# The last stage's two loads per tile issued alternately on the software queue, each tile with its own count

### What is the reference?

```python
x = _layer_norm(ALPHA * x + gate1 * mix, ln1_w[l], ln1_b[l])
u2 = _layer_norm(x) * (1.0 + scale2) + shift2
y = _hier_moe(u2.reshape(B * S, D), w_group[l], b_group[l], w_router[l], b_router[l],
              w1[l], w3[l], w2[l]).reshape(B, S, D)      # y = first choice + second choice
x = _layer_norm(ALPHA * x + gate2 * y, ln2_w[l], ln2_b[l])
```

### What does the change do?

GpSimd now issues, for each tile in turn, the adding load of the first choice and a plain load of the second choice, both on the software queue. The first six tiles are issued at once; from then on GpSimd takes the root of tile n - 6 and waits for the add of tile n - 6 before it issues tile n. The count of the first choice is one for each tile (six semaphores in turn, reused from earlier loads, which leave them at 16), no longer one for four tiles. SyncE no longer loads second choices: it only stores outputs, in order. The loads of the norm's weight and bias are issued three units earlier, and VectorE waits for the scaled weight only ahead of its first use instead of ahead of the first add.

```diff
--- before.py
+++ after.py
@@ -294,7 +294,7 @@
 
         d_cp, cp_from = d_xf[3], 16
         d_u2, d_w, d_g, d_y = sems("d_u2", 2), sems("d_w", NSLOT), sems("d_g", 2 * NUG), sems("d_y", 4)
-        d_ln2, d_acc, d_yb, d_out = sem("d_ln2"), sems("d_acc", NT // 4), sems("d_yb", 6), sems("d_out", 6)
+        d_ln2, d_acc, d_yb, d_out = sem("d_ln2"), d_win + d_ada[0:1], sems("d_yb", 6), sems("d_out", 6)
 
         mm_ada, mm_xT, mm_p, mm_band, mm_wp, mm_kq, mm_perm = (sem(n) for n in ("mm_ada", "mm_xT", "mm_p", "mm_band", "mm_wp", "mm_kq", "mm_perm"))
         mm_v, mm_sc, mm_kT, mm_kv, mm_g, mm_out, mm_roT = (sem(n) for n in ("mm_v", "mm_sc", "mm_kT", "mm_kv", "mm_g", "mm_out", "mm_roT"))
@@ -1288,7 +1288,8 @@
             st3 = lambda n, i: stat[:, 192 + n * 4 + i:193 + n * 4 + i]
 
             def f_add(n):
-                dve.wait_ge(d_acc[n // 4], 64)
+
+                dve.wait_ge(d_acc[n % 6], 16 + 16 * (n // 6 + 1))
                 dve.wait_ge(d_yb[n % 6], 16 * (n // 6 + 1))
                 dve.scalar_tensor_tensor(out=acc[n], in0=yb_[n % 6], scalar=1.0, in1=acc[n], op0=ALU.mult, op1=ALU.add, accum_out=st3(n, 0)).then_inc(v_add, 1)
                 dve.wait_ge(v_add, n + 1)
@@ -1296,6 +1297,8 @@
 
             def f_in(n):
                 dve.wait_ge(a_q3, n + 1)
+                if n == 0:
+                    dve.wait_ge(a_ln2w, 1)
                 ln_sums(192 + n * 4, 0, NT + n, LN_EPS / (ALPHA * ALPHA))
                 if n >= 6:
                     dve.wait_ge(d_out[n % 6], 16 * (n // 6))
@@ -1306,7 +1309,6 @@
                 dve.wait_ge(v_p2, NT + n + 1)
                 dve.scalar_tensor_tensor(out=ot[n % 6], in0=ot[n % 6], scalar=st3(n, 3), in1=ln2b_b, op0=ALU.mult, op1=ALU.add).then_inc(v_o, 1)
 
-            dve.wait_ge(a_ln2w, 1)
             for n in range(NT):
                 f_add(n)
                 if n:
@@ -1516,8 +1518,12 @@
             for i in range(4):
                 pool.wait_ge(d_y[i], 16 * len(range(i, 2 * NU, 4)))
             for n in range(NT):
-                pool.dma_start(out=acc[n], in_=ytok[n * 128:(n + 1) * 128, :], accum_op=ALU.add).then_inc(d_acc[n // 4], 16)
-            for n in range(NT):
+                if n >= 6:
+                    root(192 + (n - 6) * 4, 0, NT + n - 6)
+                    pool.wait_ge(v_add, n - 5)
+                pool.dma_start(out=acc[n], in_=ytok[n * 128:(n + 1) * 128, :], accum_op=ALU.add).then_inc(d_acc[n % 6], 16)
+                pool.dma_start(out=yb_[n % 6], in_=ytok[T + n * 128:T + (n + 1) * 128, :]).then_inc(d_yb[n % 6], 16)
+            for n in range(NT - 6, NT):
                 root(192 + n * 4, 0, NT + n)
 
 
@@ -1552,20 +1558,11 @@
                 sp.dma_start(out=xin2[t % 2], in_=x[t * 128:(t + 1) * 128, :]).then_inc(d_x[t % 2], 16)
             sp.wait_ge(mm_o, NT)
             sp.dma_start(out=trif, in_=c_tri).then_inc(d_tri, 16)
-            sp.wait_ge(mm_y, 2 * NU)
+
+            sp.wait_ge(mm_y, 2 * (NU - 3) + 2)
             sp.dma_start(out=ln2w_b, in_=ln2w.partition_broadcast(128)).then_inc(d_ln2, 16)
             sp.dma_start(out=ln2b_b, in_=ln2b.partition_broadcast(128)).then_inc(d_ln2, 16)
-            for i in range(4):
-                sp.wait_ge(d_y[i], 16 * len(range(i, 2 * NU, 4)))
-            for n in range(NT):
-                if n >= 6:
-                    sp.wait_ge(v_add, n - 5)
-                sp.dma_start(out=yb_[n % 6], in_=ytok[T + n * 128:T + (n + 1) * 128, :]).then_inc(d_yb[n % 6], 16)
-                if n >= 3:
-                    m = n - 3
-                    sp.wait_ge(v_o, m + 1)
-                    sp.dma_start(out=out[m * 128:(m + 1) * 128, :], in_=ot[m % 6]).then_inc(d_out[m % 6], 16)
-            for m in range(NT - 3, NT):
+            for m in range(NT):
                 sp.wait_ge(v_o, m + 1)
                 sp.dma_start(out=out[m * 128:(m + 1) * 128, :], in_=ot[m % 6]).then_inc(d_out[m % 6], 16)
             for i in range(6):
```

### Where does the old version spend its time?

The page is one execution under the profiler, slowest core; times in us unless marked ns, Lnnn a source line. Parts: engine busy times, 40 slices in busy tenths (PEclk is TensorE's granted clock), DMA queues, the critical chain, the costliest instruction groups (busy, mean ns, idle before and its releaser), DMA issues.

```text
span 1137.3 us, 16511 instructions; the slowest of 8 cores (1074.7 to 1137.3 us)
## 1 busy us (share of the span) xinstructions
PE 733.4 (64%) x5308; PEld 500.9 (44%) x5308; DVE 582.8 (51%) x1111; ACT 299.2 (26%) x470; POOL 460.2 (40%) x476
## 2 busy tenths in 40 slices
PE   0246987889955975796434977888778779880000
PEld 0223554545522543464333655665555556560000
DVE  4144364575836675688462434434343344460777
ACT  2324635545312332233000211211111121110222
POOL 3212554552211133233245445556465556535222
PEclk9988988989986876787577888989898889895555
DMA  9996058699992126975403599999999998519984
GB/s 174 194 196 131 20 125 136 94 122 131 111 120 102 38 56 112 184 149 104 66 0 72 103 225 267 254 261 194 197 192 210 218 196 150 109 31 218 257 283 163
DMA packets 47570, 169.58 MB, mean 149 GB/s; under 512 B 19450, under 2 KB 20218, under 8 KB 39936
## 3 DMA queue, kind: packets, MB, share of 16 engines
q0 software_dynamic: 36544, 133.39, 63.2%
q1 hardware_dynamic: 10944, 35.14, 9.6%
HBM read 263.46 MB, written 74.45 MB: 297 GB/s over the span
## 4 chain that ended last, share of the span: by engine, by line
PE 31%; DMA 29%; DVE 16%; issue 11%; POOL 7%; ACT 3%; another core or an unknown queue 1%; DVEq 1%; POOLq 0%; SPq 0%; ACTq 0%
DMA ytok<-M 10%; DMA M<-u2d,M 7%; PE pp L373 6%; PE pp L643 6%; DMA M<-w_ada 5%; PE pp L383 4%; DMA M<-ytok 4%; DMA M<-x 2%; PE pp L549 2%; PE pp L656 2%; POOL RC L1337 2%; PE pp L629 2%; DVE M L1269 2%; PE pp L567 2%; DVE M L1293 1%
## 5 line engine op out<-in xcount | busy, mean ns | idle before, releaser
L643 PE MATMUL pp<-M 128*128 128x256 bf16 x1504 | 198.4, 295 | 5.2 <-issue 3.9
L643 PEld LDWEIGHTS pp<-M 128*128 128x128 bf16 x1504 | 157.1, 106 | 38.1 <-issue 9.5
L1337 POOL TENSOR_TENSOR RC<-RC 128x1 f32<-128x1 f32 x64 | 73.6, 1150 | 230.7 <-DVE RC L896 229.6
L1513 POOL DMA_INDIRECT ytok<-M x94 | 95.0, 1011 | 165.2 <-DVE M L1269 140.8
L1269 DVE SCALAR_TENSOR_TENSOR M<-pp,M,G 128x1024 f32<-128x1024 f32 x94 | 116.8, 1279 | 69.0 <-DMA ytok<-M 61.8
L629 PE MATMUL pp<-RC,M 128*128 128x128 bf16 x752 | 63.9, 245 | 74.5 <-DMA M<-u2d,M 56.6
L835 ACT ACTIVATE M<-pp 128x1024 bf16<-128x1024 bf16 x47 | 48.1, 1024 | 238.2 <-PE pp L629 203.7
L1284 DVE TENSOR_TENSOR M<-pp,M 128x512 bf16<-128x512 f32 x47 | 32.5, 690 | 152.8 <-remote 82.9
L1498 POOL DMA_INDIRECT M<-u2d,M x94 | 96.7, 1028 | 32.5 <-issue 25.1
L373 PE MATMUL pp<-M 128*128 128x512 bf16 x384 | 101.4, 415 | 3.2 <-ACT M L693 3.2
L629 PEld LDWEIGHTS pp<-RC,M 128*128 128x128 bf16 x752 | 54.3, 110 | 92.7 <-issue 87.2
(11 more groups left out here) (202 smaller groups left out, 1206.8 us busy)
## 6 DMA issues: line engine op xcount, KB each, us to landing
M<-w POOLq DMA_DIRECT2D x24, 1536.0 KB
M<-x SPq DMA_DIRECT2D x26, 512.0 KB, 4.4
M<-w_ada POOLq DMA_DIRECT2D x12, 1024.0 KB, 22.7
wbf<-w POOLq DMA_DIRECT2D x8, 1536.0 KB, 34.6
M<-wbf POOLq DMA_DIRECT2D x8, 1536.0 KB
M<-ytok SPq DMA_DIRECT2D x16, 512.0 KB, 6.8
M<-ytok POOLq DMA_DIRECT2D x16, 512.0 KB, 25.7
out<-M SPq DMA_DIRECT2D x16, 512.0 KB, 3.1
```

What stands on the lines that cost most here:

```text
L643: q = pe.matmul(pb(2 + a)[:, fc * 256:(fc + 1) * 256], lhsT=ws[sl][:, k, fc * 128:(fc + 1) * 128], rhs=uTg[s % 2][:, k, :], start=(k == 0) ...
L1337: pool.tensor_tensor(out=stat[:, c0 + 3:c0 + 4], in0=stat[:, c0 + 3:c0 + 4], in1=negh[:, 0:1], op=ALU.pow).then_inc(g_rs[kind], 1)
L1513: pool.indirect_dma_start(out=ytok, out_offset=bass.IndirectOffsetOnAxis(ap=sidx[:, col:col + 1], axis=0), in_=yst[n % 4], in_offset=None, ...
```

### How fast was the old version?

| | before |
|---|---|
| time, median of 3 runs (lowest to highest) | 1126.0 us (1122.03 to 1130.42) |
| the profiled execution's own time | 1138.88 us |
| its span, slowest core (core 1) | 1137.3 us |
| spans of the 8 cores | 1074.7 to 1137.3 us |
| busy in the span: PE, DVE, ACT, POOL | 733.4, 582.8, 299.2, 460.2 us |
| software queue: MB, share of 16 engines | 133.39, 63.2% |
| hardware queue: MB, share of 16 engines | 35.14, 9.6% |
| last scatter landed, last matmul ended | about 1029 and 1016 us from the start |

### Faster or slower?

The edit saved 1.4% of the run time.

The changed kernel takes 1118.6 us (median of 17 runs, 1105.24 to 1146.87), against 1129.65 us for the kernel before in runs beside it. The ratio is 0.9859, with a 95% interval of 0.9823 to 0.9895: 1.41% faster, some 15.9 us (11.9 to 20.0). The ratios here are taken only from executions in which neither die of the chip was disturbed, which is why this one isn't the quotient of the two medians; three of the experiments have only one such execution each, so that of them the stage alone is used.

The account below looks back on a forecast made before the run. Transfers were to bound the last stage: 25.17 MB at 270 GB/s, 93 us, plus some 2 us of start, ending near 1125 against about 1135. That gain of some 10 us gave 1116 us, range 1104 to 1132.

Parts of the forecast that it names:

- The earlier start: Stage after the last scatter: VectorE's first add waits for 1 MB on one queue, so starts about 10 us earlier.
- The 4 us: Wait for the first add's 1 MB on one queue at some 280 GB/s, instead of 16.27 us.
- The account of what was in flight: Kernel before, ahead of the first add: four first choices needed, with six second choices also in flight.
- The transfers as the bound of the whole stage: Last stage: VectorE would ask for 362 GB/s, so transfers bound it: 25.17 MB at 270 GB/s, 93 us.
- The slices of 210 GB/s: Last stage before the change: transfers gave 210 to 285 GB/s while adding loads were under way.
- The norm's loads as off the path: Loads of the norm's weight and bias: moving them forward is off the path, no gain counted.
- The feared price of the software queue: Rival: second choices cost 2.66 us each on the software queue, transfers 109 us, kernel 1136 us; slower by over 1% 0.15.
- faster by over 1%: Whole kernel: outcome of a gain above 1%, given a chance of 0.42.
- within 1%: Whole kernel: outcome of a change of no more than 1%, given a chance of 0.43.

### Why was the prediction right, and where its steps were not?

**The main cause.** The stage after the last scatter became 14.7 us shorter (106.85 to 92.15 us), because VectorE's first add comes 10.55 us sooner after the first load (7.8 instead of 18.35 us) and the adds behind it are fed steadily enough to keep that lead (74.35 us from the first to the last, instead of 76.15); another 2.45 us lie ahead of the first load. Steps between the kernels measured divide the gain: an own count for each first choice, with nothing else changed, took the stage to 103.05 us (3.8 us). The stores put five tiles behind the loads in SyncE's order instead of three, so that second choices are asked for six tiles ahead and not some three, took it to 97.3 us (5.75 us). The norm's loads issued earlier and the first choices paced six tiles ahead took it to 95.05 us (2.25 us, of which 1.75 us lie ahead of the first load). Both choices alternating on the one software queue took it to 92.15 us (2.9 us). That is one order of undoing it, and the parts depend on each other: with all the rest of the change in place, counting in fours again cost 9.5 us.

**The earlier start: right in kind, near in size partly by luck.** The forecast was that the first add would come some 10 us earlier, because 1 MB on one queue takes 4 us where the group of four took 16.27 us. It came 7.8 us after the first load instead of 18.35 us, 10.55 us sooner. The 4 us were too few: the second of tile 0's two loads landed 7.7 us after the first was issued, and the first bytes moved only after 1.7 us. The forecast's own figures would have given 12 us, and it named 10 without a reason. The account of what was in flight was wrong in one point: it had six second choices beside the first choices, as there are six buffers. The trace of before shows four issued at 1029.49 us and the fifth at 1055.67 us, behind the first store.

**The transfers as the bound of the whole stage: right.** The forecast took 270 GB/s as the mean over the stage's 25.17 MB, so 93 us, and from that 10 us of gain. From the issue of the first load to the landing of the last store the stage now takes 91.3 us (103.7 us before, medians of the 8 cores), a mean of 276 GB/s and 12.4 us less. The adds now follow each other every 4.99 us, where VectorE alone needs 4.34 us, with a wait of about 0.6 us ahead of most; in the stretch from 1020 to 1100 us the transfers moved 272 to 310 GB/s. The slices of 210 GB/s from which the forecast drew its lower bound were no property of the mixture: from 1044 to 1055 us before, the engines were busy with adding loads alone, at 211 GB/s. That is the queue run dry behind a store, and the change takes it away.

**What the forecast did not see.** It read the six buffers as loads six tiles ahead. A queue's program order decides that: the load of tile n + 1 stood behind the store of tile n - 3, and the store behind the second pass on VectorE. While that order stood, most of the earlier start was given back: with the own count alone the first add gained 8.25 us and the span from the first to the last add grew from 76.15 to 81.0 us, the middle tiles coming every 7.6 us; the kernel's time changed by 0.23%, within its interval. With the stores moved five tiles behind as well, the kernel was 0.87% faster (ratio 0.9913, 0.9865 to 0.9961).

**The norm's loads as off the path: wrong.** The forecast held that issuing the norm's weight and bias earlier brings nothing. With these two loads put back to after the last unit, the way from the last scaling pass to the first load of the stage was 7.35 us instead of 4.85, and the stage 94.85 us instead of 92.15. Nothing on VectorE waited for them, but the whole stage waits for the last scatter, and that landed right behind them: 0.3 to 0.4 us after the later of the two on each core, 3.6 to 7.7 us after its own issue, instead of 2.1 us with the loads out of the way.

**The feared price of the software queue: not there.** The strongest way to a slower kernel was that a plain load of 512 KB costs 2.66 us of the engines on the software queue, as the adding load did, against 1.47 us on the hardware queue. In the changed kernel the pair took 68.7% of 95.8 us for 16 tiles, 4.11 us; 2.66 and 1.47 us make 4.13. So in the queue's own share the plain load costs about what it cost on the hardware queue, and the 2.66 us belonged to the adding load. With the second choices on the hardware queue, equally far ahead, the stage was 2.9 us longer, not shorter. The Trainium skill, on the page "DMA: Bandwidth & Descriptors", section "Issuing engines are not separate DMA queues", says that transfers end up on the same 16 engines whichever engine issues them, and that issuing from several only saves time of the issuing sequencer. The equal price fits the first half; the second does not cover the 2.9 us that two queues cost here. The forecast's working of this rival has a slip: 109 us of transfers from 1031 us end at 1140 us, 5 us later than before, so some 1131 us for the kernel and not 1136. Nothing else rests on it.

**Why one queue does better.** With two queues, equally far ahead, the first add waits for the first choice of its own tile, while second choices of later tiles pass it: that load landed 10.1 us after its issue, when the second choices of tiles 0, 1 and 2 were in after 3.6, 5.2 and 9.3 us. With both choices alternating on one queue the two loads of tile 0 landed after 6.0 and 7.7 us, and tile 1's first choice only after 10.2 us, so the first add came after 7.8 us and not 10.3. Part of it is a late start: the first adding load began to move 5.1 us after its issue where SyncE issued six loads at the same time, and 1.7 us after it where it did not; why, no run shows. From then on the two queues moved alike, 146 packets each from 1018 to 1022 us on the slowest core. The Trainium skill, on the same page, section "Queues, rings and completion order", says that each engine goes round the queues that have work for it; the equal packets agree.

**The sum.** The forecast was 1116 us, and 1118.6 us was measured; that they lie so near is partly luck, as the forecast started from 1126.0 us, and the kernel before took 1129.65 us in the runs beside the changed one. Of the gain, 10 us were forecast and 15.9 us measured (1.41%), and the forecast gave "faster by over 1%" no more chance than "within 1%" (0.42 and 0.43). In the stage, the part from the first load on, to which the forecast gave its 10 us, became 12.35 us shorter (99.5 to 87.15 us), as the mean rate of the transfers rose from 243 to 276 GB/s; the other 2.45 us lie ahead of the first load, where it put nothing.

### What carries over to other kernels?

Look at what a queue's program order puts ahead of a load, not at the number of buffers: a store that waits for a finished tile, placed three tiles behind on the same queue, turned six buffers into some three tiles ahead and cost 5.75 us in one stage of 16 tiles. A finer count paid here only as far as the data then arrived in the order of its use: by itself it gave 3.8 us of the stage, and together with the rest it was worth 9.5. Loads that nobody waits for yet can still be on the path, if the transfer that everyone waits for is in flight beside them.

### What did the hardware show that was not expected?

Loads that add into SBUF, alone on the engines, kept them full at 211 GB/s (the kernel before, 1044 to 1055 us). Plain loads and stores alone did about twice that: in the kernel before with an own count and the stores five tiles behind, the slices after the adding loads had ended gave 401 to 422 GB/s (1015 to 1109 us, core 2, 40 slices):

```profile
GB/s 263 270 268 282 265 286 213 272 267 282 272 279 270 275 282 265 275 286 263 275 244 274 284 268 275 293 401 418 418 422 420 218 124 110 180 44 223 45 178 0
```

From 1077 to 1089 us there, almost nothing but the hardware queue moved:

```profile
DMA packets 1368, 4.97 MB, mean 414 GB/s; under 512 B 156, under 2 KB 156, under 8 KB 1367
...
q1 hardware_dynamic: 1364, 4.95, 101.0%
```

As an estimate from these rates, an adding load of 512 KB takes about 2.5 us of the engines, and in the changed kernel a third of the stage's bytes takes some 40 us (16 times 2.5) of the 87 us (68.7% and 21.9% of 95.8) in which the engines were at work. Whether plain loads and a third pass on VectorE would be better was not tried.

An adding load on the software queue also began late when SyncE issued loads at the same moment: 4.8 us after its issue in the kernel before (four loads beside it) and 5.1 us with six on the hardware queue in the changed kernel, against 1.7 us in the changed kernel itself and in the changed kernel counted in fours (medians of the 8 cores). The order of GpSimd's own issues differs between these kernels too, so the cause stays open.
